# Decoder trunk step on one core: GELU moved to the evacuation of the S5 output, and the gate's products read that output in its stored order

**Profile.** One profiled execution on the slowest core, in us unless ns is written; L12 is line 12 of the kernel. 1 busy time (PEld: TensorE's weight loads), 2 busy tenths in 40 slices (PEclk: granted clock), 3 DMA queues, 4 the chain that ended last, 5 costly groups with the idle time before them and its releaser, 6 DMA issues. The chain is left out here.

```text
span 1466.3 us, 32227 instructions
## 1 busy us (share of the span) xinstructions
PE 1343.8 (92%) x14048; PEld 1226.5 (84%) x14048; DVE 726.9 (50%) x1489; ACT 451.0 (31%) x809; POOL 413.8 (28%) x414
## 2 busy tenths in 40 slices
PE   3798999999489999999999999999999989986997
PEld 3797899999388989899998889899896688886875
DVE  6438527253445646372727365562623539855042
ACT  6122121221324425252525242332424421021131
POOL 6115555553121312122222203131110043245300
PEclk7798999999699999999999999999997999998999
DMA  5431233331521312122232213132216474432342
GB/s 188 82 104 46 68 98 92 110 106 39 130 66 51 97 56 75 58 68 80 69 84 68 77 39 97 51 85 60 68 55 210 113 248 146 139 91 82 122 144 72
DMA packets 165661, 136.98 MB, mean 93 GB/s; under 512 B 33743, under 2 KB 154624, under 8 KB 165392
## 3 DMA queue, kind: packets, MB, share of 16 engines
q1 hardware_dynamic: 159817, 125.03, 29.5%
q10 hardware_dynamic: 5703, 9.89, 2.1%
HBM read 91.36 MB, written 42.34 MB: 91 GB/s over the span
## 5 line engine op out<-in xcount | busy, mean ns | idle before, releaser
L311 PE MATMUL f_ps<-h_hi,fw_hi 128*128 128x384 f32 (+1 forms) x968 | 341.3, 353 | 16.3 <-POOL h_hi L1254 6.1
L313 PE MATMUL f_ps<-h_hi,fw_lo 128*128 128x384 f32 (+1 forms) x968 | 318.1, 329 | 0.0
L1222 POOL TENSOR_TENSOR fw_lo<-fw,fw_hi 128x1024 fp32r<-128x1024 f32 x48 | 115.2, 2399 | 664.1 <-ACT fw_hi L1280 664.1
L312 PE MATMUL f_ps<-h_lo,fw_hi 128*128 128x384 f32 (+1 forms) x864 | 282.4, 327 | 0.0
L311 PEld LDWEIGHTS f_ps<-h_hi,fw_hi 128*128 128x128 f32 x968 | 183.4, 190 | 33.0 <-issue 16.1
L313 PEld LDWEIGHTS f_ps<-h_hi,fw_lo 128*128 128x128 f32 x968 | 183.5, 190 | 0.0
L311 PE MATMUL proj_ps<-h_hi,whi 128*128 128x384 f32 (+1 forms) x504 | 171.2, 340 | 1.1 <-PEq L220 1.1
L312 PEld LDWEIGHTS f_ps<-h_lo,fw_hi 128*128 128x128 f32 x864 | 163.3, 189 | 4.1 <-issue 4.1
L312 PE MATMUL proj_ps<-h_lo,whi 128*128 128x384 f32 (+1 forms) x504 | 166.3, 330 | 0.0
L313 PE MATMUL proj_ps<-h_hi,wlo 128*128 128x384 f32 (+1 forms) x504 | 166.3, 330 | 0.0
L1325 ACT ACTIVATE f_out<-f_ps 128x384 f32<-128x384 f32 (+1 forms) x108 | 50.9, 474 | 240.9 <-PE f_ps L313 240.7
(11 more groups left out here) (426 smaller groups left out, 2635.1 us busy)
## 6 DMA issues: line engine op xcount, KB each, us to landing
fw<-in_w_in_dram SPq DMA_DIRECT2D x36, 512.0 KB, 4.6
projected<-f_out SPq DMA_DIRECT2D x72, 192.0 KB, 1.9
wst<-in_w_in_dram SPq DMA_DIRECT2D x21, 512.0 KB, 5.0
projected<-proj_out SPq DMA_DIRECT2D x17, 544.5 KB, 3.1
f_out<-projected SPq DMA_DIRECT2D x48, 192.0 KB, 2.4
raw<-projected SPq DMA_DIRECT2D x8, 838.5 KB, 7.6
projected<-f_out SPq DMA_DIRECT2D x36, 160.0 KB, 2.1
branch_z<-projected ACTq DMA_DIRECT2D x8, 544.0 KB, 5.0
```

Source lines behind the costliest of these rows:

```text
L311: pe.matmul(out, whi, xhi, start=first, stop=False)
L312: pe.matmul(out, whi, xlo, start=False, stop=False)
L313: return pe.matmul(out, wlo, xhi, start=False, stop=last)
L1222: pool.tensor_tensor(wlo[:, g % 2], wst[:, g % 2], whi[:, g % 2].bitcast(F32), ALU.subtract).then_inc(fw_lo, 1)
```

**Old kernel.**

| what | value |
|---|---|
| median of 3 runs | 1465.02 us (1462.95 to 1467.26) |
| profiled execution, its own time | 1468.08 us |
| span in the profile | 1466.3 us |
| TensorE busy | 1343.8 us (92%) |
| VectorE, ScalarE, GpSimd busy | 726.9, 451.0, 413.8 us |
| granted clock of TensorE, 1103 to 1122 us | 0.50 (1.2 GHz) |
| granted clock of TensorE, 1124 to 1152 us | 1.00 (2.4 GHz) |
| TensorE busy in 1144 to 1152 us | 6.15 of 8.00 us |

**Computes.**

```python
# s5_mix, 512 channels in 32 groups of 16; hr, hi: states of the scan
y = einsum('btgn,gcn->btgc', hr, c_re) - einsum('btgn,gcn->btgc', hi, c_im)
y = y + d_skip * u
y = gelu(y.reshape(bt, t, S5_W))
y = y * sigmoid(y @ w_glu)
# trunk_layer
u_s5 = (y_s5 * silu(s5_z)) @ w_up_s5
```

**Change tried.** GELU is applied by the ScalarE instruction that takes the S5 output from PSUM in the earlier phase. The three GELU passes of the last tile are gone. The loaded output stays in its stored order, so that the moving operand of the gate's products, and one input of the VectorE product with the S5 gate columns, step through SBUF with 136 elements (544 bytes) between neighbours. The stored output now lies where the low part of the gated result is written, so that the low parts are all made after the last piece. `glu(0)` and `glu(1)` stand ahead of the 128 small products with the old states (L2193), the later pieces move up, and three of the 12 pieces instead of four stand behind the last tile. `w_glu` is issued ahead of the S5 output. The wait ahead of the next block's evacuation is for all 8 stores of a block.

```diff
-                        act.wait_ge(y_st, 16 * b)
+                        act.wait_ge(y_st, 16 * L * b)
                     act.wait_ge(y_mm, at + 1)
-                    act.activation(ycut[:, gr, :], Q[3][:, 0:n * J5].rearrange("p (g j) -> p g j", g=n), ACT.Copy).then_inc(y_sb, 1)
+                    act.activation(ycut[:, gr, :], Q[3][:, 0:n * J5].rearrange("p (g j) -> p g j", g=n), ACT.Gelu_apprx_tanh).then_inc(y_sb, 1)
...
-        act_y, u5, acc = e.early[:, WB:KT], e.early[:, KT + WB:2 * KT], e.early[:, KT:2 * KT]
-        y5 = e.early[:, 0:WB].rearrange("p b (t j) -> p b t j", t=L5)
+        u5, acc = e.early[:, KT + WB:2 * KT], e.early[:, KT:2 * KT]
+        y5 = e.early[:, WB:KT].rearrange("p b (t j) -> p b t j", t=L5)
+        act_y = y5.rearrange("p b t j -> p b j t")
...
+                        sp.dma_start(w5, io["s5_w_glu"][0].rearrange("(k p) m -> p k m", p=P)).then_inc(w5_loaded, 16)
                         sp.dma_start(y5, e.y5_scr).then_inc(y5_loaded, 16)
-                        sp.dma_start(w5, io["s5_w_glu"][0].rearrange("(k p) m -> p k m", p=P)).then_inc(w5_loaded, 16)
...
-                    def gelu_part(c):
-                        at, n = CH[c]
-                        if c == 0:
-                            act.wait_ge(y5_loaded, 16)
-                        act.activation(act_y[:, :, at:at + n].rearrange("p b (j t) -> p b j t", t=L5),
-                                       y5[:, :, :, at // L5:(at + n) // L5].rearrange("p b t j -> p b j t"), ACT.Gelu_apprx_tanh).then_inc(gelu, 1)
...
                     if not t.prompt:
-                        evacuate("Z0")
-
+                        gate_part(0)
+                        gate_part(1)
                         act.wait_ge(ev["zo_mm"], 1)
...
-                            gelu_part(0)
-                            gate_part(0)
+                            gate_part(2)
                             act.wait_ge(ev["tw_mm"], i * 2 + (c + 1))
                             act.activation(vz[rows], tw_[rows], ACT.Copy, scale=-1.0).then_inc(ev["nz_sb"], 1)
-                            gate_part(1)
-                            gelu_part(1)
-                            gate_part(2)
+                            gate_part(3)
...
                     def inner5(c):
                         at, n = CH[c]
-                        dve.wait_ge(gelu, c + 1)
+                        dve.wait_ge(y5_loaded, 16)
                         dve.wait_ge(z5_loaded, 16)
-                        tt(u5[:, :, at:at + n], act_y[:, :, at:at + n], u5[:, :, at:at + n], ALU.mult).then_inc(u_made, 1)
+                        x = u5[:, :, at:at + n].rearrange("p b (j t) -> p b j t", t=L5)
+                        tt(x, act_y[:, :, at // L5:(at + n) // L5, :], x, ALU.mult).then_inc(u_made, 1)
...
                     def low5(c):
                         at, n = CH[c]
-                        dve.wait_ge(f_mm, GLU0 + WB * (c + 1))
-                        dve.wait_ge(u_made, c + 1)
+                        dve.wait_ge(f_mm, GLU0 + WB * 3)
+                        dve.wait_ge(u_made, 3)
...
-                        low5(0)
                         for q in range(2 * WB, 3 * WB):
                             outer5(q)
+                        low5(0)
                         low5(1)
                         low5(2)
...
-                    if m == 0:
-                        pe.wait_ge(gelu, c + 1)
+                    if q == 0:
+                        pe.wait_ge(y5_loaded, 16)
                     pe.wait_ge(f_free, GLU0 + q + 1)
                     for k in range(WB):
-                        mm = mm_(fps[(GLU0 + q) % 2][:, 0:n], w5[:, k, m * P:(m + 1) * P], act_y[:, k, at:at + n], start=k == 0, stop=k == WB - 1)
+                        mm = mm_(fps[(GLU0 + q) % 2][:, 0:n], w5[:, k, m * P:(m + 1) * P], act_y[:, k, at // L5:(at + n) // L5, :], start=k == 0, stop=k == WB - 1)
...
                         fill("Z0")
+                        glu(0)
+                        glu(1)
...
                         mm.then_inc(ev["zo2_mm"], 1)
-                        glu(0)
+                        glu(2)
...
                         mm.then_inc(ev["tw_mm"], 1)
-                        glu(1)
+                        glu(3)
...
-                for q in range(2 * WB, 3 * WB):
+                for q in range(2 * WB + 1, 3 * WB):
                     glu(q)
```

More of the change, by code:

```diff
@@ L1068, in phase_rwkv @@
         lo_of = (e.h_hi[:, WB:KT], yl, e.h_hi[:, WB:KT])
-        (y5_loaded, w5_loaded, z5_loaded, gelu, u_made, out5, hi5, lo5, r_prod, r_hi, r_lo, gated, summed, m_hi, m_lo,
+        (y5_loaded, w5_loaded, z5_loaded, u_made, out5, hi5, lo5, r_prod, r_hi, r_lo, gated, summed, m_hi, m_lo,
          t_loaded, flip_old, flip, tails, taken, stored, p_ready, p_chain, p_mm, p_out, p_hi, p_lo) = [sem("e_" + n) for n in (
-             "y5_loaded", "w5_loaded", "z5_loaded", "gelu", "u_made", "out5", "hi5", "lo5", "r_prod", "r_hi", "r_lo", "gated", "summed",
+             "y5_loaded", "w5_loaded", "z5_loaded", "u_made", "out5", "hi5", "lo5", "r_prod", "r_hi", "r_lo", "gated", "summed",
              "m_hi", "m_lo", "t_loaded", "flip_old", "flip", "tails", "taken", "stored", "p_ready", "p_chain", "p_mm", "p_out", "p_hi", "p_lo")]
@@ L1346, in high5 @@
                         at, n = CH[c]
-                        act.wait_ge(gelu, 3)
                         act.wait_ge(out5, WB * (c + 1))
@@ L1404, in body @@
                     if not t.prompt:
-                        gate_part(3)
                         gate_part(4)
@@ L1409, in body @@
                     if not t.prompt:
-                        gelu_part(2)
                         high5(0)
@@ L2234, in turn_state @@
                             mm.then_inc(ev["so_mm"], 1)
-                        glu(2)
+                        glu(4)
                         update(0)
                         update(1)
-                        glu(3)
-                        glu(4)
+                        glu(5)
                         update(2)
                         update(3)
-                        glu(5)
+                        glu(6)
                         pe.wait_ge(ev["o0_sb"], 2 * TILES + 2)
@@ L2245, in body @@
                         turn_state(1)
-                        glu(6)
+                        glu(7)
                         turn_state(2)
                         turn_state(3)
-                        glu(7)
+                        glu(8)
                     fill("ON")
```

**Forecast.** TensorE was taken to set the pace where the change acts. The terms: 1465 + 26 (stride) + 1 (VectorE's strided input) - 3 (gains) = 1489 us; forecast 1488 us, range 1460 to 1496.

**Effect.** Change in run time: +2.0%.

The changed kernel took 1494.47 us (median of 4 runs, 1491.4 to 1497.51) beside 1464.35 us for the kernel before in the same comparison: ratio 1.0203, 95% interval 1.0176 to 1.023, about 30 us slower. The profiled execution took 1497.51 us with a span of 1495.8 us; TensorE was busy for 1373.7 us of it, against 1343.8 us before.

What follows compares the result with a forecast made beforehand.

Steps and rivals of the forecast that it cites:

- Step 1: Where the change acts, TensorE sets the pace with hardly an idle microsecond; ScalarE and VectorE only follow.
- Step 2: Gate products' moving reads, if bound like ScalarE's strided GELU (3.0 us, contiguous copy 1.48), take some 1.7 ns per element.
- Step 3: Gate pieces: a 384-column record goes from 0.34 to about 0.65 us; eleven full-clock pieces cost 26 us more, piece 0 nothing.
- Step 4: Apart from TensorE's stride: new order and saved ScalarE work together gain about 1 to 2 us; the sum takes 3 us.
- The early place of the first two pieces: Gate pieces 0 and 1 moved ahead meet the load, while small products may run faster behind them; part of the gain.
- The wait for the load: Ahead of early pieces 0 and 1: load lands near 1111 us, TensorE ready about 1107, so 4 us new idle time.
- The small products with the old states: TensorE's 7.03 us of small products may run faster behind the early pieces 0 and 1.
- ScalarE's saved work: Two GELU passes of 3.0 us, one shorter, three 1.28 us table loads go; about 2 us of TensorE's later waiting concerned.
- VectorE's stride: VectorE's strided input to its product with the S5 gate columns adds about a microsecond.
- The side forecast against: Gate products: float32 columns taken slowly enough that stride is free; 1463 us, or 1459 with better clock; no separate chance.

**Why the prediction was right, and where its sizes were off.**

**The cause.** The change moved GELU to an earlier phase and let the gate's products read the S5 output in its stored order. The kernel became 30 us slower because TensorE's moving operand is read from SBUF with 544 bytes between neighbouring float32 columns, at about half the pace of contiguous ones, in a stage where TensorE sets the end. Shown three ways: with this one access pattern undone (contiguous runs, and ScalarE putting the tokens in order as it reads PSUM) and all else of the change kept, the kernel took 1467.4 us beside 1466.7 us of the kernel before (ratio 1.0007, interval 0.9996 to 1.0017); with only a strided pattern added to the kernel before it took 1493.3 us (ratio 1.0186, interval 1.0171 to 1.0201); and with the step varied from piece to piece (varied steps) a wide piece (384 columns, one of 12 pieces of the gate's product) took 2.97 us at steps of 4 and 8 bytes, 4.22 us at 12, and 5.65 to 5.71 us at 16, 20 and 32.

The forecast was 1488 us with a range of 1460 to 1496 and a chance of one half for slower. The range took in both the price of the stride and no price at all, and 1494.5 us lies at its upper end: the mechanism was named, as an if, and not much more than that was claimed.

**Step 1: TensorE sets the pace there, so whatever it gains or loses counts in full.** This held. The pieces of the gate's product were busy for 33.2 us before and for 64.5 us after, 31.3 us more, and the time rose by 30 us (26 to 34 us by the interval).

**Step 2: the stride halves the read, by the sign that ScalarE's GELU pass over strided SBUF took 3.0 us and a contiguous copy 1.48 us.** This held, and it was the step that decided. The two passes differ in the function too, and the prediction did not part the two. The traces do: from PSUM, 408 contiguous columns took 512 ns as a copy before and 511 ns with GELU after, and VectorE's product with the S5 gate columns took 1.75 us with contiguous inputs and 2.92 us with one strided.

The Trainium skill, page "SBUF — State Buffer", section "Specifications (TRN2)", says that SBUF is read in lines of 16 bytes and wants two or more hits in a line for full pace. The pieces by step agree: 8 bytes between columns, two in a line, was all but free, 12 bytes, four columns in three lines, took 4.22 us, three quarters of the full price, and 16, 20 and 32 bytes, one in a line, took 5.65 to 5.71 us.

**Step 3: the size.** The prediction gave a record of 384 columns (an eighth of a wide piece) 0.65 us, at 1.7 ns a column, and 26 us in all, with the first piece free at the low clock. A record took 5.67 / 8 = 0.71 us, 1.85 ns a column. The seven wide pieces after the first cost about 5.7 - 2.75 = 2.95 us more each, 20.7 us, the four narrow ones (320 columns) 4.7 - 2.2 = 2.5 us each, 10 us, and the first took about 5.7 us instead of 4.98. That is 31.3 us: the term was 5 us too small. Its source does not bear the figure either. ScalarE's two passes differ by 3.0 - 1.5 = 1.5 us for 1536 elements, which is 0.5 us per 512 elements more and not the 0.9 us that was written; the whole strided pass took 3.0 us / 1536 = 1.95 ns an element. That 1.7 ns came near the measured 1.85 ns is in part luck.

**Step 4: the rest gains a little.** The text gave 1 to 2 us and the sum took 3 us less 1 us for VectorE, 2 us net; the sum came to 1489 us, the forecast to 1488 us, and the measured time is 1494.5 us. In the changed kernel itself the rest cannot be told from nothing: 30 us in all beside 31.3 us of the stride. Without the stride it missed: the rest of the change measured as no difference (ratio 1.0007, at most 0.6 us gained by the interval). The early place of the first two pieces, counted as part of the gain, cost some 2 us: with contiguous runs and these two pieces back in their old place the kernel took 1465.0 us (ratio to the kernel before 0.9982, interval 0.9967 to 0.9998) beside 1467.4 us. Its terms:

- The wait for the load was forecast as 4 us and was 2.4 us in the changed kernel, 3.7 us with contiguous runs and 4.5 us with the varied steps. This was seen rightly.
- The small products with the old states did run faster behind dense pieces. With contiguous runs, and with the varied steps, the granted clock was 1.00 and they took 3.9 us instead of 7.0 us; in the trace of the changed kernel it was 0.73 and they took 5.1 us. This too.
- ScalarE's saved work did not free TensorE. It was three GELU passes and five table loads (seven in the last tile before, two after), where the prediction counted three loads. With contiguous runs TensorE still waited 2.98 us for ScalarE ahead of a piece, where it had waited 1.85 us right behind the piece at that place before, because ScalarE itself now waited 6.14 us for a row sum of VectorE, and VectorE had no slack: 16.9 of 17.0 us busy, two strided products 1.2 us longer each. The prediction counted VectorE's stride as about one microsecond; it was 1.2 + 1.2 + 1.0, about 3.3 us, and without TensorE's stride the waits put the first two of the three on the path. No run takes back VectorE's stride alone, so this share stays read and not tested.
- Behind that wait the clock was low: the piece ran in 4.32 us, with a granted clock of 0.50 in the 3 us that began with it, where a piece at full clock takes 2.75 to 2.85 us.
- The low parts of the gated result, all made late now, had no term in the sum. TensorE stood 2.88 us for them ahead of the up projection, beside 0.57 + 0.99 us before. Yet from the last evacuation to the end the kernel with contiguous runs took 303.9 us and the kernel before 304.2 us, so no cost of it shows.

**The side forecast against,** that a float32 product takes its columns slowly enough to hide the stride, is half true. A contiguous wide piece that ran wholly at the half clock took 5.49 us, and the strided first piece, at the half clock for its first 3.0 us, took about 5.7 us: there the stride is nearly hidden. (The 4.98 us of the first piece before had the clock rise near its end.) At the full clock the stride cost 2.95 us. TensorE at 2.4 GHz takes float32 columns in 0.90 ns each, and the strided operand gave one in 1.85 ns.

**What to carry to other kernels.**

When a layout change moves a stride from a cheap pass to the moving operand of TensorE, price it by a strided pass that is already in the trace: GELU over strided SBUF took twice a copy's time, and that ratio (3.0 to 1.48 us; on TensorE 5.67 to 2.75 us) foretold the cost on an engine where every microsecond counts. Move the reordering to where it is free: runs of two or more neighbours in the moving operand, and the permutation in the evacuation from PSUM, which took 491 ns with 48 elements between neighbours and 490 ns without. And before counting a saved pass as a gain, look at which engine the freed one will wait for next; here ScalarE's time became a wait for VectorE.

**What the runs showed of the hardware.**

- A strided read of the moving operand costs by distance only up to a point. For a piece of 384 columns (eight float32 records) it was 2.97 us at 8 bytes, beside 2.85 us contiguous, 4.22 us at 12 bytes, and 5.65 to 5.76 us at 16, 20, 32 and 544 bytes, so 0.71 us a record or 1.85 ns a column in place of 0.34 us and 0.90 ns.
- Runs of two neighbours at a pitch of 64 bytes cost nothing: 2.33 us for 320 columns, 2.32 us contiguous.
- Two strided float32 pieces in a row took 11.34 us, about 5.7 us each, though the granted clock was 0.50 for the first 3.0 us and 1.00 for 7 us further on: the supply of columns, not TensorE, set their pace.
- Steps of 192 bytes (384 columns) and 160 bytes (320 columns) gave 1.74 and 1.96 ns a column in a record, where 544 bytes gave 1.85 and 1.83. No run tells why.
- The evacuation from PSUM with 192 bytes between neighbours cost no more than a contiguous one, 491 and 490 ns.
